# A decoder layer on eight cores: both key blocks' scores in one step, and sample attention merged over heads

**Profiler page.** The page is one execution under the profiler, slowest core; times in us unless marked ns, Lnnn a source line. Parts: engine busy times, 40 slices in busy tenths (PEclk is TensorE's granted clock), DMA queues, the critical chain, the costliest instruction groups (busy, mean ns, idle before and its releaser), DMA issues.

```text
span 1261.5 us, 24341 instructions; the slowest of 8 cores (1255.1 to 1261.5 us)
## 1 busy us (share of the span) xinstructions
PE 1224.6 (97%) x8268; PEld 706.0 (56%) x8268; DVE 688.7 (55%) x1290; ACT 371.7 (29%) x748; POOL 274.7 (22%) x395
## 2 busy tenths in 40 slices
PE   5899999999999999999999999999999999999997
PEld 2556544666545555665565466555555556565663
DVE  2744433444444456667556566785665665743444
ACT  3311200111202233444144344434433433220112
POOL 1111000100111223333133233332323221311012
PEclk9999999999999999999999999999999999999999
DMA  9166725555478923243889346459412364384462
GB/s 242 42 142 136 145 52 132 116 128 137 97 124 222 233 76 66 71 114 52 212 185 196 81 82 138 76 109 233 125 51 42 77 153 81 66 213 113 102 110 100
DMA packets 50590, 153.76 MB, mean 122 GB/s; under 512 B 6216, under 2 KB 9672, under 8 KB 50312
## 3 DMA queue, kind: packets, MB, share of 16 engines
q0 software_dynamic: 29664, 92.29, 39.8%
q1 hardware_dynamic: 17928, 58.57, 13.2%
q10 hardware_dynamic: 2880, 1.36, 0.4%
HBM read 190.92 MB, written 34.61 MB: 179 GB/s over the span
## 4 chain that ended last, share of the span: by engine, by line
PE 93%; DMA 2%; DVE 2%; issue 2%; ACT 0%; DVEq 0%; POOL 0%; ACTq 0%; POOLq 0%
PE ps L428 49%; PE ps L459 24%; PE ps L482 8%; PE ps L636 4%; PE ps L415 1%; DMA gus<-keep 1%; PE ps L534 1%; PE ps L439 1%; DMA gfms<-gfm 1%; PE ps L643 1%; PE ps L476 1%; PE ps L622 1%; PE ps L546 1%; DMA gus<-wgu 1%; PE ps L520 0%
## 5 line engine op out<-in xcount | busy, mean ns | idle before, releaser
L428 PE MATMUL ps<-hT,gus 128*128 128x384 bf16 (+1 forms) x3520 | 559.1, 316 | 7.8 <-DVE th L1015 3.1
L428 PEld LDWEIGHTS ps<-hT,gus 128*128 128x128 bf16 x3520 | 341.4, 98 | 203.0 <-issue 13.5
L763 ACT ACTIVATE th<-ps 128x384 f32<-128x384 f32 (+1 forms) x264 | 125.0, 473 | 533.7 <-PE ps L428 532.4
L1015 DVE SCALAR_TENSOR_TENSOR th<-th,ps 128x384 f32<-128x384 f32 (+1 forms) x264 | 139.9, 530 | 245.4 <-ACT th L763 245.0
L459 PE MATMUL ps<-wds,hid 128*128 128x512 bf16 x1188 | 267.1, 379 | 1.1 <-DVE xres L1044 1.1
L459 PEld LDWEIGHTS ps<-wds,hid 128*128 128x128 bf16 x1188 | 114.2, 98 | 132.4 <-issue 2.9
L1356 POOL TENSOR_TENSOR stat<-stat,mhalf 128x1 f32<-128x1 f32 x121 | 82.2, 681 | 441.3 <-DVE stat L971 426.6
L1044 DVE SCALAR_TENSOR_TENSOR xres<-ps,xres 128x512 f32<-128x512 f32 x132 | 91.1, 690 | 140.9 <-PE ps L459 140.8
L1024 DVE TENSOR_TENSOR hid<-ps,th 128x384 bf16<-128x384 f32 (+1 forms) x220 | 116.7, 531 | 31.7 <-PE ps L428 19.7
L428 PE MATMUL ps<-wreg,gus 128*128 128x384 bf16 x704 | 118.2, 326 | 3.3 <-DVE wreg L992 3.3
L482 PE MATMUL ps<-wreg,hTm 128*128 128x512 bf16 (+1 forms) x552 | 115.2, 351 | 0.0
(11 more groups left out here) (118 smaller groups left out, 794.5 us busy)
## 6 DMA issues: line engine op xcount, KB each, us to landing
gus<-wgu POOLq DMA_DIRECT2D x70, 512.0 KB, 6.5
wds<-wd POOLq DMA_DIRECT2D x60, 384.0 KB, 7.1
gus<-keep POOLq DMA_DIRECT2D x40, 512.0 KB, 4.6
keep<-gus SPq DMA_DIRECT2D x29, 512.0 KB, 5.1
xres<-xin SPq DMA_DIRECT2D x18, 512.0 KB, 13.7
yout<-xres SPq DMA_DIRECT2D x17, 512.0 KB, 3.1
aside<-xres SPq DMA_DIRECT2D x12, 512.0 KB, 6.5
xres<-aside SPq DMA_DIRECT2D x12, 512.0 KB, 10.8
```

Source lines behind the costliest of these rows:

```text
L428: i = e.matmul(ps[:, b, 0:w], lhsT=gus[q % 3][:, half + kc * 128: half + (kc + 1) * 128], rhs=hT_cols(st, st + w)[:, kc, :], start=(kc == ...
L763: e.activation(out=th[n % 2][:, 0:w], in_=ps[:, RING_NO["g", n] % 3, 0:w], func=AF.Tanh, scale=0.5).then_inc(S["a_th"], 1)
L1015: e.scalar_tensor_tensor(out=t, in0=t, scalar=1.0, in1=ps[:, RING_NO["g", n] % 3, 0:w], op0=ALU.add, op1=ALU.mult).then_inc(S["v_gs"], 1)
```

**Starting point.**

| | before |
|---|---|
| time, median of 3 | 1262.55 us (1261.33 to 1263.23) |
| profiled execution | 1263.02 us, span 1261.5 us |
| spans of the eight cores | 1255.1 to 1261.5 us |
| mean granted TensorE clock | 0.997 to 0.999 |
| busy: TensorE / VectorE / ScalarE / GpSimd | 97% / 55% / 29% / 22% |
| TensorE's share of the chain that ended last | 93% |
| idle time of TensorE before the gate and up matmuls (L428, 3520 of them) | 7.8 us, of it 3.1 us until the gate product (L1015) |
| idle time of TensorE before the score matmuls (L534, 256 of them) | 0.0 us |

**Computes.**

```python
def _sink_attend(q, k, v, valid, sinks):
    s = jnp.einsum('...qkgd,...skd->...kgqs', q, k).astype(jnp.float32) * (HEAD_DIM ** -0.5)
    s = jnp.where(valid, s, -jnp.inf)
    ...
    p = jax.nn.softmax(jnp.concatenate([s, sink], axis=-1), axis=-1)[..., :-1]
    return jnp.einsum('...kgqs,...skd->...qkgd', p.astype(v.dtype), v)

# prompt: blocks of 128 queries against the 128 keys before them and their own 128 keys
# sample: 4 new tokens of each sequence against its 128 cached keys and the new ones
q = _rope(q, pos); k = _rope(k, pos)            # 8 query heads and 2 key heads of 64
ya = _swa_prompt(q, k, v, attn_sinks[l])        # or _swa_sample for the sample group
yg = _gmlp(gelu(u), rms(gelu(gv)), ws, b_s)
x = x + _out_proj(ya, yg, norm_attn_out[l], norm_gmlp_out[l], w_out[l])
```

**Modification.** The scores of a prompt tile against the key block before it (`blk` 0) and against its own (`blk` 1) were computed in stages 9 and 10, both in banks 6 and 7. Now both are computed in stage 9, first the own block's in banks 4 and 5, where u and gv have been, and then the other block's in banks 6 and 7. The exponentials of all four banks follow in stage 9, those of the own block first; the masks stay two to a stage, in the new order. The next tile's q, k and v products wait for the exponentials that read banks 4 and 5, instead of the gelu of u and gv. In the last tile a matmul of the sample scores takes the two heads of a key head in one half of the partitions at once, and a matmul of the attended values all four heads of a key head.

```diff
 def q_proj(gt):
-    e.wait_ge(S["v_u"], gt - 1)
+    e.wait_ge(S["a_exp"], 4 * (gt - 2) + 1)
 def kv_proj(gt):
-    e.wait_ge(S["v_gv"], gt - 1)
+    e.wait_ge(S["a_exp"], 4 * (gt - 2) + 2)
 def scores(gt, blk):
-            e.wait_ge(S["a_kT"], gt + 1)
-            e.wait_ge(S["a_qT"], gt)
+            if blk == 1:
+                e.wait_ge(S["a_kT"], gt + 1)
+                e.wait_ge(S["a_qT"], gt)
+                e.wait_ge(S["v_u"], gt)
+                e.wait_ge(S["v_gv"], gt)
+            elif gt >= 2:
+                e.wait_ge(S["v_x2"], gt - 1)
             for par in range(2):
-                if blk == 0 and gt >= 2:
-                    e.wait_ge(S["v_x2"], gt - 1)
-                if blk == 1:
-                    e.wait_ge(S["a_exp"], 4 * (gt - 1) + par + 1)
...
-                        i = e.matmul(ps[:, 6 + par, (g * 2 + pp) * 128:(g * 2 + pp + 1) * 128],
+                        i = e.matmul(ps[:, (6, 4)[blk] + par, (g * 2 + pp) * 128:(g * 2 + pp + 1) * 128],
 def sample_scores(gt, part):
-                for h in range(8):
-                    par, hq = h % 2, h // 2
-                    e.matmul(ps[:, 6 + par, hq * 64 + b:hq * 64 + 64:16], lhsT=kTc[par * 64:par * 64 + 64, b, h // 4, :],
-                             rhs=qT[par * 64:par * 64 + 64, hq, b:64:16], start=True, stop=True, skip_group_check=True)
+                for g in range(2):
+                    for par in range(2):
+                        s4 = ps[:, 6 + par, 0:256].rearrange("p (h q) -> p h q", h=4)
+                        e.matmul(s4[:, 2 * g:2 * g + 2, b:64:16], lhsT=kTc[par * 64:par * 64 + 64, b, g, :],
+                                 rhs=qT[par * 64:par * 64 + 64, 2 * g:2 * g + 2, b:64:16], start=True, stop=True,
+                                 skip_group_check=True)
 def sample_attend(gt, part):
-                for h in range(8):
-                    i = e.matmul(ps[0:65, 4, h * 64 + b:h * 64 + 64:16], lhsT=vaugc[:, b, h // 4, :],
-                                 rhs=PT[:, h % 2, (h // 2) * 64 + b:(h // 2) * 64 + 64:16], start=False,
-                                 stop=(b == 15 and h == 7), skip_group_check=True)
+                for g in range(2):
+                    o5 = ps[0:65, 4, :].rearrange("p (h u q) -> p u h q", h=4, u=2)
+                    p5 = PT[:, 0:2, 0:256].rearrange("p u (h q) -> p u h q", h=4)
+                    i = e.matmul(o5[:, :, 2 * g:2 * g + 2, b:64:16], lhsT=vaugc[:, b, g, :],
+                                 rhs=p5[:, :, 2 * g:2 * g + 2, b:64:16], start=False,
+                                 stop=(b == 15 and g == 1), skip_group_check=True)
 def mix_step(gt, st):                # TensorE
-            elif st in (9, 10):
-                scores(gt, st - 9)
+            elif st == 9:
+                scores(gt, 1)
+                scores(gt, 0)
 def exps(gt, blk):
-                e.wait_ge(S["pe_sc"], 4 * (gt - 1) + pi + 1)
+                e.wait_ge(S["pe_sc"], 4 * (gt - 1) + 2 * (1 - blk) + par + 1)
...
-                e.activation(out=PT[:, pi, :], in_=bank(6 + par), func=AF.Exp, scale=0.125).then_inc(S["a_exp"], 1)
+                e.activation(out=PT[:, pi, :], in_=bank((6, 4)[blk] + par), func=AF.Exp, scale=0.125).then_inc(S["a_exp"], 1)
 def mix_after(gt, st):               # ScalarE
-            elif st in (9, 10):
-                exps(gt, st - 9)
+            elif st == 9:
+                exps(gt, 1)
+                exps(gt, 0)
 def mask(gt, blk):                   # GpSimd
-                e.wait_ge(S["a_exp"], 4 * (gt - 1) + pi + 1)
+                e.wait_ge(S["a_exp"], 4 * (gt - 1) + 2 * (1 - blk) + par + 1)
...
                 if st in (9, 10) and 0 < gt < LAST:
-                    mask(gt, st - 9)
+                    mask(gt, 10 - st)
```

**After the run.** New time over old: 0.9949, so faster.

| | before | after |
|---|---|---|
| time, median | 1262.62 us | 1256.31 us |
| ratio after to before, 95% interval | | 0.9949 (0.9935 to 0.9964) |
| spans of the eight cores, profiled execution | 1255.1 to 1261.5 us | 1249.4 to 1255.9 us |

The kernel is faster by 0.51%, 6.4 us (4.5 to 8.2 us by the interval). Single executions that the other state of the chip disturbed are left out of the ratio.

A forecast was written before the change was run, and what follows sets the result against it. The prediction took TensorE to bound the kernel (97% busy). From 1262.62 us, 4.2 us off for sample attention, nothing for fewer visits and at most 0.5 us for earlier masks gave 1258.2 us, between 1255.3 and 1261.5.

The forecast's parts named there:

- TensorE's own time decides: Whole kernel: TensorE is busy 97% of the span and carries 93% of the chain, so its own time and waits count.
- step 5: Second block's masks, and the weight loads GpSimd issues behind them, start earlier: a gain of at most 0.5 us.
- A thin matmul costs the same with more columns, so sample attention saves 4.2 us: Last tile: scores from 128 to 64 matmuls (0.94 us less), attending from 128 to 32 (3.3 us less), 4.2 us together.
- One visit of the scores fewer saves nothing: Each tile's score blocks: eight scores and eight transposes take 0.89 us, 56 ns each, so merging two visits saves nothing.
- Four exponentials in one stage might hold back the next tanh: ScalarE, 2.4 us in one stage: TensorE waits 0.5 us at 16 tiles, 8 us, 1266 us in all; slower had chance 0.06.

**Why the prediction was right on the direction and the range, and wrong on half of the mechanism.**

The forecast was 1258.2 us (1255.3 to 1261.5), faster; measured were 1256.3 us, 0.51% less with an interval of 0.36 to 0.65%. The main cause of the gain is the sample attention of one tile with its heads merged: alone it took 4.7 us off (ratio 0.9963, interval 0.9950 to 0.9975), of which the timeline shows 4.1. The rest is one visit fewer at each of 16 tiles, 3.4 us in the chain, of which a new wait gives back 0.8; a visit is a stretch of score matmuls, which use 64 of TensorE's 128 rows, between matmuls that use all 128. 4.1 + 3.4 - 0.8 = 6.7 us; the 6.4 measured have an interval of 4.5 to 8.2. The prediction had 4.2 us for the sample attention, nothing for the visits and a gain of at most 0.5 us for earlier masks. That the time lies in its range is in part luck: a gain of 3.4 us and a loss of 0.8 us were left out, and the range was wide enough for the 1.9 us by which the forecast was off.

1. *TensorE's own time decides.* Right. It stays at 97% busy, and its wait before the gate and up matmuls went from 7.8 to 7.9 us on the slowest core, though that sum hides the new wait of 0.8 us in tile 16 (step 5).

2. *A thin matmul costs the same with more columns, so sample attention saves 4.2 us.* Right on the price; that it is the price of the weight load, as the prediction took it, no run separates. An attend matmul took 34 ns with four columns and 35 ns with sixteen (0.56 us for 16); a score matmul took 14.7 ns with four and 16 ns with eight (0.52 us for 32). That makes 0.84 + 3.24 = 4.1 us.

3. *One visit of the scores fewer saves nothing.* This step failed; the term was set to 0 and is 0.21 us for a tile, 3.4 us in all. The prediction divided the time of eight scores and the eight transposes behind them, 0.89 us, by 16, got 56 ns, the price of a transpose alone, and concluded that there was no fixed cost. That was a coincidence of two unlike sums. Sixteen scores in one visit take 0.57 us where eight take 0.34, so eight more cost 0.23 us, 29 ns each, where one over all 128 rows takes 56 ns: matmuls on the two halves of the rows run side by side, and in the trace their starts come in pairs 13 to 19 ns apart, a pair about every 56 ns. The rest of a visit is fixed: about 0.1 us before the first score and 0.1 us behind the last. With the scores computed over all 128 rows (which adds up two heads and is not the layer's attention) both gaps were gone, each score cost 56 ns, and the kernel took the same time (ratio 0.9964 with 128 rows, 0.9963 with 64). So eight half-row scores with the fixed cost happen to take what eight full-row scores take without it. What would have shown it in the trace before: the q product right behind a visit took 1.83 us, and a product of the same size elsewhere 1.73 us.

   It is the number of visits and not the new banks: with the second block put back into its own stage, in the new banks and with the new waits, the time was that of the merged sample attention alone (ratio 0.9963 both, and 4.6 us less both in the span averaged over the cores). With one visit, and the masks of tile 16 held back so that the new wait is gone, that span was 7.7 us shorter: 3.1 us (7.7 - 4.6) for the 16 visits, near the chain's 3.4. The Trainium skill states on the page "TensorEngine Tiling (Array Packing)", under "Key Properties", that a change of tiling mode drains TensorE, while a change of tile within a mode does not; the trace agrees, with about 0.2 us for each visit and no such gap between the scores of one visit, which use both halves of the rows.

4. *Four exponentials in one stage might hold back the next tanh.* This did not happen. The exponentials take 603 ns each, and with the masks of tile 16 held back, but the exponentials as in the change, TensorE had no wait left there.

5. *The masks and the weight loads behind them start earlier, worth up to 0.5 us.* Wrong in sign. GpSimd's masks and VectorE's scaling of gv held each other up before the change too: in tile 16 the scaling began 0.05 us ahead of a mask and took 0.74 us, and the mask took 1.70 us instead of 1.15. In the change VectorE's steps come later in the stage, since the transposes that they wait for stand behind sixteen scores instead of eight (its first step starts 0.89 us behind the first exponential instead of 0.65, the first mask 0.74 us behind it in both kernels), and the mask is 0.18 us ahead of the scaling; now the mask takes 1.15 us and the scaling 1.52, in tile 16 and in most others. That is most of the 12 us by which VectorE is busier. In tile 16, where a second scaling follows for the output, the masks of the second block now run beside it (they start 3.59 us behind the first exponential instead of 4.24), and it took 2.95 us instead of 1.64. There the next gate product was late and TensorE waited 0.77 us. With the four masks held back the scalings took 0.74 and 0.75 us and the wait was gone. In the other tiles no new wait of TensorE before the gate and up matmuls shows.

The two parts do not stand apart, either. With the two score blocks put together and the sample attention left as before, the kernel took only 1.0 us less (ratio 0.9992, 0.9983 to 1.0002), though the chain at a visit was as short as in the whole change. That kernel has the wait of 0.8 us, and on four of eight cores the granted clock fell from 2.4 to 1.2 GHz behind the first 64 thin attend matmuls, so that a gate and up unit took 4.44 us instead of 2.76. With the sample attending merged as well, no core showed a drop there, and the span averaged over the cores was 5.6 us shorter than before (5.2 to 6.0), near 3.4 - 0.8 + 3.2 = 5.8. Why the same thin matmuls kept the full clock on all cores in the profiled execution of the kernel before stays open; their place in time does not tell the two apart, as they start at 1044.9 to 1050.5 us on the eight cores of the one and at 1045.1 to 1051.6 us on those of the other. Drops may cost the kernel before something too: in the timed executions behind the ratios, a core's mean granted clock was 0.995 or less in 31 cases of 256 where the attend matmuls were thin, and in 4 of 240 where they were merged. At what time the clock fell in these is not on record, and thin matmuls are not its only occasion: the slowest core of the profiled executions before and after the change had a drop near 431 us too, behind a wait of 2.3 and 2.7 us for weights.

**What to carry to other kernels.**

Price a visit to half-row matmuls by its two ends: read from the trace when the first of them starts after the matmul before it, and when the next full-row matmul starts after the last, and put work of one kind side by side. An average that equals another price does not show that a fixed cost is zero; look for a second length of the same visit, or for what the step behind it takes. When a change moves work on GpSimd in time, see what VectorE does in that moment, and which of the two comes first.

**What the runs showed of the hardware.**

- Going from 128-row to 64-row matmuls and back costs about 0.1 us each way, the same at visits of 8 and of 16 matmuls, and nothing where the scores use 128 rows.
- A matmul of 4 to 16 columns has nearly one price here: 34 ns with 4 columns and 35 ns with 16, for 128 rows and 65 weight columns.
- VectorE's scaling of 128 x 512 elements with two tensors in SBUF took 0.74 us alone, 1.52 us with one of GpSimd's masks ahead of it and 2.95 us beside two; where the scaling was ahead, it took 0.74 us and the mask 1.70 us instead of 1.15. The Trainium skill says on the page "SBUF — State Buffer", under "SBUF: two separate sides", that VectorE and GpSimd share one pair of ports, which whoever comes first holds for a whole instruction, and that VectorE with two SBUF inputs meets a GpSimd operation that reads SBUF there; the trace agrees, as each of the three scalings that were held up ended 0.55 us behind the end of the last mask beside it. The one of 2.95 us appears in the trace 0.12 us ahead of its first mask (1000.80 against 1000.92 us) and ended behind both masks all the same.
- Behind 64 matmuls of four columns the granted clock fell to the lower level on four of eight cores in one profiled execution, and the gate and up unit behind took 1.68 us more (4.44 us instead of 2.76); in the profiled execution of the kernel before the same 64 matmuls left the clock at 2.4 GHz on all eight.
